# At most two loads of weights under way from the ninth weight half on, in a decoder layer on eight cores

### What is the reference?

```python
def reference(x, mem, positions, ...):
    h = x
    for l in range(DEPTH):                       # DEPTH = 1
        proj = rmsnorm(h, norm_mix_g[l]) @ w_in[l]        # q, k, v of two groups of 8 heads
        o_a = merge_heads(dilated_window_attention(qa, ka, va))
        o_b = merge_heads(stick_breaking_attention(qb, kb, vb))
        mixed = jnp.concatenate([rmsnorm(o_a, out_norm_g_dil[l]), rmsnorm(o_b, out_norm_g_sb[l])], axis=-1)
        h = h + mixed @ w_out[l]
        h_n = rmsnorm(h, norm_mem_g[l])
        mem_n = rmsnorm(mem, norm_memtok_g[l])
        h = h + memory_cross_attention(h_n, mem_n, w_q_mem[l], w_kv_mem[l], ...)
        h_n = rmsnorm(h, norm_ffn_g[l])
        # per token: 8 heads x 16 experts of 16,384, a row of u and a row of v each
        h = h + peer_ffn(h_n, w_q_peer[l], peer_sub_keys[l], peer_u[l], peer_v[l])
    return h
```

### What does the change do?

SyncE, before it issues half n with n >= 8, waits also until half n - 2 has landed. So at most two loads of weights are under way at a time from there on. The first eight halves, the other loads, their order and all that the other engines do are as before.

```diff
@@ -364,6 +364,7 @@
                 for n in range(first, last):
                     if n >= WSLOTS:
                         sp.wait_ge(w_used, n - WSLOTS + 1)
+                        sp.wait_ge(w_loaded[(n - 2) % WSLOTS], 16 * ((n - 2) // WSLOTS + 1))
                     sp.dma_start(ring[n % WSLOTS], weights[n]).then_inc(w_loaded[n % WSLOTS], 16)
```

### Where does the old version spend its time?

The page is one execution under the profiler, slowest core; times in us unless marked ns, Lnnn a source line. Parts: engine busy times, 40 slices in busy tenths (PEclk is TensorE's granted clock), DMA queues, the critical chain, the costliest instruction groups (busy, mean ns, idle before and its releaser), DMA issues.

```text
span 236.5 us, 4285 instructions; the slowest of 8 cores (229.6 to 236.5 us)
## 1 busy us (share of the span) xinstructions
PE 141.1 (60%) x1716; PEld 106.3 (45%) x1716; DVE 128.4 (54%) x432; ACT 67.2 (28%) x170; POOL 43.2 (18%) x50
## 2 busy tenths in 40 slices
PE   7589999998999958489598031401350606050443
PEld 7489988886777846288477011101120202020211
DVE  0299956498285433421219859989644434444461
ACT  4751588646726520401011392020000000000000
POOL 3100000000000000000005123333443334444520
PEclk9979999999999997859979755755775665556575
DMA  7999999999999999994991999999999999999990
GB/s 182 286 334 335 328 334 337 337 346 351 270 327 351 345 327 340 345 326 154 280 309 33 331 284 301 334 338 348 346 348 335 341 338 340 341 321 338 332 346 26
DMA packets 11188, 72.50 MB, mean 307 GB/s; under 512 B 1312, under 2 KB 1568, under 8 KB 3232
## 3 DMA queue, kind: packets, MB, share of 16 engines
q1 hardware_dynamic: 6176, 38.61, 49.9%
q0 software_dynamic: 4896, 33.56, 42.3%
q10 hardware_dynamic: 96, 0.07, 0.1%
HBM read 72.10 MB, written 0.13 MB: 305 GB/s over the span
## 4 chain that ended last, share of the span: by engine, by line
DMA 33%; PE 31%; DVE 19%; issue 8%; ACT 7%; SPq 1%; POOLq 0%; DVEq 0%; ACTq 0%
DMA room<-uv_rows,expert_i 29%; PE ps L525 5%; PE ps L513 5%; PE ps L456 5%; DMA room<-weights 4%; PE ps L467 4%; DVE room L1406 4%; PE ps L684 3%; DVE junk L1352 2%; ACT w_hi L830 2%; PE ps L536 1%; DVE ring_lo L1069 1%; PE ps L480 1%; PE ps L763 1%; PE ps L710 1%
## 5 line engine op out<-in xcount | busy, mean ns | idle before, releaser
L763 PE MATMUL ps<-room,k_memt 128*32 128x256 f32 x256 | 28.0, 610 | 65.7 <-DVE k_memt L1416 65.7
L1406 DVE SCALAR_TENSOR_TENSOR room<-room,mem_rows 128x1024 f32<-128x1024 f32 x32 | 38.5, 1225 | 32.7 <-DMA room<-uv_rows,expert_i 32.6
L763 PEld LDWEIGHTS ps<-room,k_memt 128*32 128x32 f32 x256 | 10.8, 165 | 82.4 <-DVE k_memt L1416 72.1
L432 POOL DMA_INDIRECT room<-uv_rows,expert_i x30 | 35.1, 1171 | 58.3 <-DMA room<-uv_rows,expert_i 45.5
L525 PE MATMUL ps<-room,turned 128*32 128x128 f32 x576 | 20.4, 295 | 6.1 <-issue 5.8
L1016 ACT ACTIVATE acts<-dots 128x4 f32<-128x4 f32 (+1 forms) x9 | 1.8, 205 | 73.6 <-DVE room L1406 73.6
L342 POOL TENSOR_TENSOR stage<-stage 128x4 f32<-128x4 f32 x1 | 0.2, 197 | 116.2 <-DVE stage L1335 116.2
L525 PEld LDWEIGHTS ps<-room,turned 128*32 128x32 f32 x576 | 17.4, 118 | 8.0 <-issue 7.2
L1069 DVE TENSOR_TENSOR ring_lo<-room,w_hi 128x2048 fp32r<-128x2048 f32 x6 | 13.7, 2290 | 8.4 <-ACT w_hi L830 8.4
L467 PE MATMUL ps<-stage,x_rows 128*128 128x256 f32 x64 | 14.8, 384 | 1.2 <-ACT room L809 1.2
L467 PEld LDWEIGHTS ps<-stage,x_rows 128*128 128x128 f32 x64 | 11.9, 190 | 3.7 <-ACT room L809 2.0
(11 more groups left out here) (208 smaller groups left out, 252.5 us busy)
## 6 DMA issues: line engine op xcount, KB each, us to landing
room<-weights SPq DMA_DIRECT2D x31, 1024.0 KB, 14.6
x_rows<-x SPq DMA_DIRECT2D x2, 512.0 KB, 4.5
room<-weights SPq DMA_DIRECT2D x2, 512.0 KB, 9.6
mem_rows<-mem SPq DMA_DIRECT2D x1, 1024.0 KB, 23.7
stage<-keys SPq DMA_DIRECT2D x1, 1024.0 KB, 12.3
const<-consts SPq DMA_DIRECT2D x1, 619.0 KB, 25.2
normed<-x SPq DMA_DIRECT2D x4, 128.0 KB, 9.3
gain_row<-ffn_gain_row SPq DMA_DIRECT2D x1, 512.0 KB, 11.8
```

What stands on the lines that cost most here:

```text
L432: pool.indirect_dma_start(out=place, out_offset=None, in_=uv_rows, in_offset=bass.IndirectOffsetOnAxis(ap=expert_i[:, j // TOPK, j % TOPK: ...
L763: ins = pe.matmul(ps[q * OWN:(q + 1) * OWN, 5, 0:FQ], spread[:, j, :], gathered[j % GSLOTS][:, D + q * FQ:][:, 0:FQ], start=(j == 0), stop ...
L1406: dve.scalar_tensor_tensor(row, row, 1.0, x_rep, ALU.mult, ALU.mult, accum_out=dots[:, j:j + 1]).then_inc(dots_done, 1)
```

### How long did it take before?

| | before |
|---|---|
| time, median of 3 (lowest to highest) | 237.29 us (236.8 to 238.13) |
| profiled execution: its time | 238.28 us |
| its span on the slowest core (all 8 cores) | 236.5 us (229.6 to 236.5) |
| PE / DVE / ACT / POOL busy | 60% / 54% / 28% / 18% |
| DMA | 72.50 MB, mean 307 GB/s |
| queue q1, loads issued by SyncE | 38.61 MB, 49.9% of the 16 engines' span |
| queue q0, the gathers | 33.56 MB, 42.3% |
| chain that ended last, by engine | DMA 33%, PE 31%, DVE 19%, issue 8%, ACT 7% |

### What happened to the run time?

The kernel now needs 1.5% more time.

| | before | after |
|---|---|---|
| time, median (lowest to highest) | 237.71 us (236.8 to 238.34) | 241.14 us (240.96 to 241.45) |
| ratio, 95% interval | | 1.0149 [1.0110, 1.0188] |
| profiled execution: its time | 238.28 us | 241.19 us |
| its spans, all cores | 229.6 to 236.5 us | 234.0 to 239.4 us |
| mean of the 8 spans | 232.6 us | 236.4 us |

The kernel became 3.4 us slower.

A forecast was written before the change was run, and what follows sets the result against it. The prediction took the chain of projections and small evictions on TensorE, ScalarE and VectorE as the bound, not the weights. Removed 0, added 0, shorter stops -0.4 us: 237.3 - 0.4 = 236.9 us, range 234.0 to 240.5.

The forecast's parts named there:

- the last four halves: Issued at 108.4 and 112.2 us, taken by TensorE only from 125.3; a few us late, they still wait; added: 0.
- The step on the restart: From the ninth half on, one whole load under way, 3.1 us, covers the restart if the DMA engines stay full.
- The rival for slower: Restart outlasts cover; about 20 loads lose 0.7 us or more each, 14 us against 8 slack; 243 us; slower 0.28.
- 8 us of slack: Ninth to twenty-eighth halves are in at about 107 us, needed by about 115.5, when the second query projection starts.
- The term for shorter stops: TensorE's mid-projection stops at 85.9 and 115.9 us, 2.91 us each; a tenth of 5.8 us comes back: -0.4 us.

### Why was the prediction wrong?

It forecast 236.9 us, within 234.0 to 240.5, no change as the likeliest. Measured were 241.14 us, ratio 1.0149 [1.0110, 1.0188].

**The main cause.** With at most two loads of weights under way, a core's DMA engines move 304 instead of 331 GB/s over 30 to 108 us. The last load of weights is issued at 123.4 us instead of 111.6 (mean of the cores), so some 1.4 MB more of weights than before are still to come as the gathers of experts start, at 122.9 us. These gathers keep the DMA engines full until the end. Beside the late weights the fourth gather is issued 11.1 instead of 7.0 us after the first, and 3.4 us of these 4.1 are left at the end of the span. Two runs show it from both sides: the kernel before with 2 MB more to load as the gathers start, and no late weight, took 1.0145 [1.0092, 1.0198] of its time; the changed kernel without the last four loads of weights, late as the others still were, took 1.0022 [0.9974, 1.0071] (it picks other experts, but as many).

**What bounds the kernel there.** The prediction had it bound by projections and small evictions, not by the weights, with the DMA engines full but not the limit. Right for the start of the gathers, which moved by only 0.5 us. But a full resource with a fixed amount to carry is a bound of its own for whatever comes behind on it. The kernel was read as one chain up to 125 us; it has a second one, of bytes.

**The step that failed: the last four halves.** The prediction let them come a few us late, as they wait for TensorE anyway, and put the added time at 0. It asked when TensorE takes each load and found slack; the gathers behind the weights were no term of its sum. Measured, they were the loss: the 1.4 MB that come beside them add 3.4 us to the span behind the first gather. TensorE did not need them early, but the DMA engines needed them gone before the gathers. The deadline of a load is the earlier of its reader's and that of the next user of the DMA engines.

**The step on the restart.** By the prediction one whole load, 3.1 us, covers the restart, and the engines stay full. Measured with one load under way: 4.9 us from issue to issue, a restart of 1.8 us, so there was cover. The Trainium skill, DMA: Bandwidth & Descriptors, section on the anatomy of one DMA, puts the fixed part of a DMA issued from GpSimd at about 2.0 us, mostly the wait until the last byte is confirmed; the 1.8 us of these loads from SyncE agree. Yet the rate fell by 8%. The mean over the cores splits that in two about equal parts: the DMA busy share over 30 to 108 us fell from 0.98 to 0.94, and the rate per busy share from 337 to 323 GB/s. With three under way 332 GB/s were back. Some 0.4 of the 2.1 MB that are missing at 108 us fall to the one hollow at 36 to 42 us, where the new wait first acts (279 instead of 347 GB/s as the mean of the cores), the rest to the stretches behind it. So a cover that was enough on average was not enough in fact. Why is open: no run here shows the sixteen engines of a core one by one. The Trainium skill, same page, section on two DMAs through the same engine, says that nothing orders DMAs across the 16 engines, by which some could run dry while the slowest still finishes the load on which the next one waits; no run here shows it.

**The rival for slower.** It had the right cause, a lost restart, and the wrong size and place. It asked for 0.7 us per load, and then for TensorE to starve. At 331 and 304 GB/s a load of 1.05 MB takes 3.2 and 3.4 to 3.5 us: 0.3 us were lost per load. TensorE waited 1.8 us for weights before the gathers, although the prediction had given them 8 us of slack, and this was made up by shorter stops.

**The term for shorter stops.** Of two stops of TensorE, 2.91 us each, the prediction let a tenth come back, and wrote -0.4 us; a tenth of 5.8 us is 0.6, which would have made the sum 236.7 us. It took the tenth because both had lasted the same; that was chance on the slowest core, as on the other seven the first lasted 2.4 to 3.2 us and the second 0.7 to 2.2. The stops of TensorE in the middle of projections fell from 4.4 to 2.7 us as a mean over the cores, so by 1.7 us. The term was mis-sized, and its gain was eaten by the 1.8 us of waits for weights. With the new wait on halves 20 to 31 only, stops were 2.1 us and waits 0.5, the first gather came 1.4 us earlier, and the time was that of the kernel before, 1.0006 [0.9984, 1.0027], although the fourth gather came 9.4 us behind the first. In bytes that is as it should be: only 0.2 MB were missing at 126 us, 0.5 us at 330 GB/s. These sums are read from single profiles.

**Not the cause by itself.** The hollow at the ninth half, 212 GB/s at 36 to 42 us on the slowest core, is the most visible mark in the page of after. A kernel with the new wait on halves 8 to 19 only has that wait too, and its fourth gather comes 7.8 us behind the first; its time, 1.0049 [0.9994, 1.0104], leaves open that a part of the loss is due to the early halves. The kernel without the last four loads has the hollow as well and took 1.0022 [0.9974, 1.0071].

### What carries over to other kernels?

Where the DMA engines are as good as always busy (0.98 here), count bytes as a chain of their own: the bytes missing when the next DMA-bound stage starts, divided by the rate, are the delay of that stage, whatever slack their readers have. A hollow in the DMA rate just ahead of such a stage is what absorbs lateness: with the new wait on either half of the loads it took up 0.9 and 0.7 of 1.0 and 0.9 MB, with the whole only 0.7 of 2.1. So the parts of such a change can each cost almost nothing. Before limiting how many loads are under way, read the price of a restart and allow for more cover than its mean: here 3.1 us of cover for a restart of 1.8 us lost 8% of the rate, and two loads of cover lost none.

### What did the runs show of the hardware that was not expected?

The page of the kernel before has this line on its instruction queue (packets, MB, share of the 16 engines' span):

```profile
q8 instruction: 13, 0.21, 0.4%
```

- TensorE's stops in the middle of a projection, at which the profile names no wait, lie where a packet of this queue comes. By the packet records of the same execution each is 16,384 bytes. On each of the eight cores one of them starts 0.1 to 1.0 us behind the start of the first stop (85.91 us on the slowest core), and TensorE goes on 2.2 to 2.4 us behind the start of the packet. The Trainium skill, Runtime: NRT & Kernel Launch, section on instruction fetch mechanics, says that an engine's sequencer fetches its instructions through a DMA queue of its own, in blocks of 16 KiB; the size of these packets agrees. So the stop is, by its place in time, a wait for instructions, as the prediction had guessed; other packets come without a stop, and no run changed the fetches alone.
- Fewer loads under way went with shorter stops: all of them in the two stretches 4.4 and 4.6 us with the queue as before, 2.7 us with two; the first alone 2.8 us with the queue as before, 1.9 us with three, 2.1 us with two (means over the cores, one profile each). With two under way seven cores have the first stop, and on six of them TensorE still goes on 2.2 to 2.3 us behind the start of the packet (2.9 us on the seventh), but the packet starts sooner: from 0.5 us before the stop to 0.4 us behind its start. This fits instructions that wait behind the loads, and no run shows more.
- Fewer bytes per busy share: with two under way the DMA engines moved 323 GB/s per busy share, with many 337, so there the busy share alone understates what was lost. This is no rule for short queues: with one under way it was 338 (222 GB/s at a share of 0.66), and all of the loss shows in the busy share.
